# Junk products during the first loads, other load order, five token-row buffers, and router queries made turned

### Which function is being tuned?

```python
n = rms_norm(x, norm_mix_g)
z = n @ w_in
glu_a, glu_b, q_c, c_kv, k_rope, gate_c, gate_m = jnp.split(z, IN_SPLITS, axis=-1)
y_conv = conformer_conv_branch(glu_a, glu_b, ...)      # u = glu_a * sigmoid(glu_b), conv of 31 taps
y_mla = mla_branch(q_c, c_kv, k_rope, ...)
merged = sigmoid(gate_c + b_gate[0]) * y_conv + sigmoid(gate_m + b_gate[1]) * y_mla
h = x + merged @ w_out
return h + peer_ffn(rms_norm(h, norm_ffn_g), peer_w_q, peer_sub_keys, peer_u, peer_v)

# peer_ffn, for a block of 128 tokens
q = (xb @ w_q).reshape(128, 8, 2, 128)
sc = jnp.einsum("thcd,hckd->thck", q, sub_keys)
s1, i1 = lax.top_k(sc[:, :, 0], 16)
s2, i2 = lax.top_k(sc[:, :, 1], 16)
# then the 16 best sums of the 256 pairs, softmax, and the sum over the chosen experts
```

### Which lines change?

- Five products of a 128x128 by a 128x512 tile of ones run on TensorE before the first real ones, into a bank that later work overwrites.
- The first half of weight slot 0 is issued first; only the 8 columns of `vec` with the first gain come before the tokens, and the rest of `vec` after slot 1. TensorE works slot 0 by halves, both parts of the first half before the second half; the column sums of squares move behind the first part of slot 1.
- Token rows go through five buffers instead of three.
- The router's products have weights on the stationary side, in 128-column blocks, as the expert panels do, so the queries come out turned; the transposes, one copy and the `query` tile go, and the key scores follow one step later than their query instead of two.
- On VectorE the scaled gain waits for the second part of `vec`, behind the first two GLU tiles, and the last convolution is cut at tap 18 instead of 22.

```diff
-LAST_CUT = 22
+LAST_CUT = 18
...
+ROWS = 5
+WARM = 5
...
         job(("query", n), [n % 2], "act", S_ROUTER + (2 + n if n < 2 else 2 * n + 1))
         if n:
-            job(("queryT", n - 1), [2 + (n - 1) % 2], "act")
-        if n > 1:
-            job(("keyscore", n - 2), [4 + n % 2], "act")
+            job(("keyscore", n - 1), [4 + (n - 1) % 2], "act")
     for p in range(PANELS):
         job(("hidden", p), [p % 2], "act", S_U + 2 * p + 1)
         if p == 0:
-            job(("queryT", 3), [3], "act")
-            job(("keyscore", 2), [4], "act")
-        if p == 1:
             job(("keyscore", 3), [5], "act")
...
-    xtok = [at(f"xtok{k}", [P, D], kib) for k, kib in enumerate((116, 120, 199))]
+    xtok = [at(f"xtok{k}", [P, D], kib) for k, kib in enumerate((116, 120, 199, 203, 207))]
...
+    warm = at("warm", [P, HALF], 203)
...
         first = ring[:, 0].rearrange("p a b -> p (a b)")
-        load(vec[:], d["vecs"], S["vec_in"])
+        load(first[:, 0:SPLIT], d["wfront"][0, :, 0:SPLIT], S["first_in"])
+        load(vec[:, 0:V_DWB], d["vecs"][:, 0:V_DWB], S["gmix_in"])
         load(xown[:, 0:half], d["xown"][:, 0:half], S["xown_in"][0])
+        load(first[:, SPLIT:2 * SPLIT], d["wfront"][0, :, SPLIT:2 * SPLIT], S["slot_in"][0])
         load(xown[:, half:KC], d["xown"][:, half:KC], S["xown_in"][1])
-        load(first[:, 0:SPLIT], d["wfront"][0, :, 0:SPLIT], S["first_in"])
-        load(first[:, SPLIT:2 * SPLIT], d["wfront"][0, :, SPLIT:2 * SPLIT], S["slot_in"][0])
+        slot(1)
+        load(vec[:, V_DWB:V_COLS], d["vecs"][:, V_DWB:V_COLS], S["vec_in"])
         load(tabs[:], d["tabs"], S["tabs_in"])
-        for s in range(1, 5):
+        for s in range(2, 5):
             slot(s)
...
-                if t >= 3:
-                    sp.wait_ge(S["xsq_ready"], t - 2)
-                load(xtok[t % 3][:], d["xtok"][t], S["xtok_in"][t])
+                if t >= ROWS:
+                    sp.wait_ge(S["xsq_ready"], t - ROWS + 1)
+                load(xtok[t % ROWS][:], d["xtok"][t], S["xtok_in"][t])
...
-        token_rows(0, 3)
+        token_rows(0, ROWS)
         tokens(5, KT)
-        token_rows(3, KT)
+        token_rows(ROWS, KT)
...
-        for t in range(KC):
+        def gated_unit(t, part, c, start):
             w = ring[:, t % RING].rearrange("p a b -> p (a b)").rearrange("p (c n) -> p c n", c=KC)
-            if t == 0:
-                pe.wait_ge(S["first_in"], 16)
-            else:
-                slot_ready(S_GLU + t)
+            return mm(ps[:, t, part * OWN:(part + 1) * OWN], w[:, c, part * P:(part + 1) * P], xgain[:, c, :],
+                      start=start, stop=c == KC - 1, skip_group_check=t == 0)
+        pe.wait_ge(S["warm_ready"], 1)
+        for n in range(WARM):
+            mm(ps[:, KC - 2, :], warm[:, 0:P], warm[:], start=True, stop=True)
+        wait_banks(pe, "glu", 0)
+        pe.wait_ge(S["first_in"], 16)
+        for half in range(2):
+            if half:
+                slot_ready(S_GLU)
+            for part in range(2):
+                for c in range(half * KC // 2, (half + 1) * KC // 2):
+                    if part == 0:
+                        pe.wait_ge(S["xgain_ready"], c + 1)
+                    last = gated_unit(0, part, c, half == 0 and part == 0 and c == 0)
+        used(last)
+        for t in range(1, KC):
+            slot_ready(S_GLU + t)
             wait_banks(pe, "glu", t)
             for part in range(2):
-                if t == 0 and part == 1:
+                if t == 1 and part == 1:
                     pe.wait_ge(S["tabs_in"], 16)
                     pe.wait_ge(S["own_sum"], 3)
                     done(mm(ps[:, KC - 1, 0:OWN], ones, gatedb[:, 0, :], start=True, stop=True))
                 for c in range(KC):
-                    if t == 0 and part == 0:
-                        pe.wait_ge(S["xgain_ready"], c + 1)
-                        if c == KC // 2:
-                            slot_ready(S_GLU)
-                    last = mm(ps[:, t, part * OWN:(part + 1) * OWN], w[:, c, part * P:(part + 1) * P], xgain[:, c, :],
-                              start=c == 0, stop=c == KC - 1)
+                    last = gated_unit(t, part, c, c == 0)
...
-        def first_queries(n):
-            wait_banks(pe, "query", n)
-            w = slot_ready(S_ROUTER + n).rearrange("p (c n) -> p c n", c=4)
-            for c in range(4):
-                if n == 0 and c < 3:
-                    pe.wait_ge(S["xn_ready"], c + 1)
-                elif n == 0:
-                    wait_read(pe, "xT", 0)
-                last = mm(ps[:, n, :], xnT[:, c, :], w[:, c, :], start=c == 0, stop=False)
+        def turned_product(s, tokens, half, bank, order, ready=None):
+            w = slot_ready(s).rearrange("p (c n) -> p c n", c=4)
+            for k, c in order:
+                if ready:
+                    ready(c)
+                last = mm(ps[:, bank, k * P:(k + 1) * P], w[:, c, k * P:(k + 1) * P], tokens[:, 4 * half + c, :],
+                          start=half == 0 and k == 0 and c == 0, stop=half == 1 and c == 3, skip_group_check=True)
             used(last)
-        first_queries(0)
+        by_block = [(k, c) for k in range(4) for c in range(4)]
+        by_chunk = [(k, c) for c in range(4) for k in range(4)]
+        def scaled(c):
+            if c < 3:
+                pe.wait_ge(S["xn_ready"], c + 1)
+            else:
+                wait_read(pe, "xT", 0)
+        wait_banks(pe, "query", 0)
+        turned_product(S_ROUTER, xnT, 0, 0, by_chunk, scaled)
         residual_turned(1)
-        first_queries(1)
-        def query_turned(n):
-            wait_banks(pe, "queryT", n)
+        wait_banks(pe, "query", 1)
+        turned_product(S_ROUTER + 1, xnT, 0, 1, by_block)
+        def key_scores(n):
+            wait_banks(pe, "keyscore", n)
             wait_read(pe, "query", n)
-            turned(2 + n % 2, [query[:, n % 2, k * P:(k + 1) * P] for k in range(4)])
-        def key_scores(n):
-            wait_banks(pe, "keyscore", n)
-            wait_read(pe, "queryT", n)
             for k in range(4):
                 last = mm(ps[:, 4 + n % 2, k * KEYS:(k + 1) * KEYS], queryT[:, n % 2, k, :], keysT[:, 4 * n + k, :], start=True,
                           stop=True)
@@ -690,33 +704,20 @@
                 pe.wait_ge(S["rdiag_ready"], 1)
                 done(mm(ps[:, 6, 0:P], ones, own_rs[:, 0:P], start=True, stop=True))
             if n < 2:
-                whole_chunks(S_ROUTER + 2 + n, xnT, 4, n)
+                turned_product(S_ROUTER + 2 + n, xnT, 1, n, by_block)
             else:
                 wait_banks(pe, "query", n)
-                whole_panel(S_ROUTER + 2 * n, xnT, n % 2)
+                for half in range(2):
+                    turned_product(S_ROUTER + 2 * n + half, xnT, half, n % 2, by_block)
             if n:
-                query_turned(n - 1)
-            if n > 1:
-                key_scores(n - 2)
-        def experts(s, half, bank):
-            w = slot_ready(s).rearrange("p (c n) -> p c n", c=4)
-            for k in range(4):
-                for c in range(4):
-                    last = mm(ps[:, bank, k * P:(k + 1) * P], w[:, c, k * P:(k + 1) * P], xsT[:, 4 * half + c, :],
-                              start=half == 0 and k == 0 and c == 0, stop=half == 1 and c == 3, skip_group_check=True)
-            used(last)
+                key_scores(n - 1)
...
         wait_read(pe, "rstd")
         for p in range(PANELS):
             wait_banks(pe, "hidden", p)
             for half in range(2):
-                experts(S_U + 2 * p + half, half, p % 2)
+                turned_product(S_U + 2 * p + half, xsT, half, p % 2, by_block)
             if p == 0:
-                query_turned(3)
-                key_scores(2)
-            if p == 1:
                 key_scores(3)
...
             wait_job(sc, "query", n)
             if n >= 2:
-                wait_job(sc, "queryT", n - 2)
-            read_out(fn(query[:, n % 2, :], ps[:, n % 2, :], ACT.Copy), "query", n)
+                wait_job(sc, "keyscore", n - 2)
+            read_out(fn(queryT[:, n % 2].rearrange("p a b -> p (a b)"), ps[:, n % 2, :], ACT.Copy), "query", n)
             if n:
-                query_turned(n - 1)
-            if n > 1:
-                key_scores(n - 2)
+                key_scores(n - 1)
...
-        v.wait_ge(S["vec_in"], 16)
+        dv.memset(warm[:], 1.0).then_inc(S["warm_ready"], 1)
+        v.wait_ge(S["gmix_in"], 16)
...
-        dv.tensor_scalar(col(C_KG, LC), vec[:, V_KG:V_KG + LC], SCALE, None, ALU.mult).then_inc(S["kgain_ready"], 1)
...
         for c in range(2):
             normed_glu(c)
+        v.wait_ge(S["vec_in"], 16)
+        dv.tensor_scalar(col(C_KG, LC), vec[:, V_KG:V_KG + LC], SCALE, None, ALU.mult).then_inc(S["kgain_ready"], 1)
```

More of the change, by code:

```diff
@@ L186, in build @@
     probsT = at("probsT", [P, KT, 2 * P], 0)
-    query = at("query", [P, 2, HALF], 8)
     queryT = at("queryT", [P, 2, 4, P], 12)
@@ L275, in build @@
```

(31 more changed lines are left out.)

### What does the profiler show before the change?

The page is one execution under the profiler, slowest core; times in us unless marked ns, Lnnn a source line. Parts: engine busy times, 40 slices in busy tenths (PEclk is TensorE's granted clock), DMA queues, the critical chain, the costliest instruction groups (busy, mean ns, idle before and its releaser), DMA issues.

```text
span 754.1 us, 9371 instructions; the slowest of 8 cores (751.6 to 754.1 us)
## 1 busy us (share of the span) xinstructions
PE 735.1 (97%) x3946; PEld 521.0 (69%) x3946; DVE 275.0 (36%) x731; ACT 150.8 (20%) x250; POOL 21.0 (3%) x23
## 2 busy tenths in 40 slices
PE   4989999999999999999999999999999999999996
PEld 4987674666564459999999999999444444444443
DVE  2794993422001149950016665665700000000002
ACT  3216424426210222000212322322100000000000
POOL 2220200000000000000000000000000000000000
PEclk9999999999999999999999999999999999999999
DMA  8997998000569897899998777777999999999960
GB/s 244 319 331 240 321 333 310 0 1 0 168 169 349 275 299 258 269 302 292 291 304 264 255 276 248 261 272 244 299 304 310 301 312 301 311 300 311 303 215 28
DMA packets 28616, 192.07 MB, mean 255 GB/s; under 512 B 3328, under 2 KB 3584, under 8 KB 6816
## 3 DMA queue, kind: packets, MB, share of 16 engines
q1 hardware_dynamic: 28576, 191.49, 78.6%
HBM read 190.95 MB, written 0.52 MB: 254 GB/s over the span
## 4 chain that ended last, share of the span: by engine, by line
PE 94%; DMA 5%; DVE 0%; SPq 0%; issue 0%; ACT 0%; DVEq 0%
PE ps L707 30%; PE ps L743 29%; PE ps L439 12%; DMA ring<-wfront 5%; PE ps L496 5%; PE ps L603 4%; PE ps L563 4%; PE ps L732 2%; PE ps L564 2%; PE ps L478 1%; PE ps L454 1%; PE ps L587 1%; PE ps L662 1%; PE ps L679 0%; PE ps L536 0%; PE ps L516 0%
## 5 line engine op out<-in xcount | busy, mean ns | idle before, releaser
L707 PE MATMUL ps<-xsT,ring 128*128 128x128 f32 x2048 | 232.8, 275 | 0.0
L707 PEld LDWEIGHTS ps<-xsT,ring 128*128 128x128 f32 x2048 | 230.3, 192 | 0.0
L743 PE MATMUL ps<-ring,hid 128*128 128x512 f32 (+1 forms) x520 | 219.9, 586 | 0.0
L743 PEld LDWEIGHTS ps<-ring,hid 128*128 128x128 f32 x520 | 98.7, 190 | 120.9 <-issue 120.5
L1328 DVE TENSOR_TENSOR h_own<-ps,h_own 128x512 f32<-128x512 f32 x1 | 0.7, 692 | 199.1 <-PE ps L743 199.1
L1067 DVE SCALAR_TENSOR_TENSOR conv<-u,vec,conv 128x128 f32<-128x128 f32 x240 | 65.3, 353 | 0.0
L949 ACT ACTIVATE hid<-ps 128x512 f32<-128x512 f32 x32 | 19.1, 598 | 190.5 <-PE ps L707 190.5
L478 PE MATMUL ps<-xgain,ring 128*128 128x158 f32 x256 | 37.1, 308 | 13.1 <-DMA ring<-wfront 13.1
L478 PEld LDWEIGHTS ps<-xgain,ring 128*128 128x128 f32 x256 | 36.4, 197 | 13.4 <-DMA ring<-wfront 13.3
L1299 DVE TENSOR_TENSOR same<-iota,selT 128x512 f16<-128x512 f16 x32 | 22.1, 689 | 64.8 <-PE ps L732 46.6
L767 ACT ACTIVATE stat<-stat 128x1 f32<-128x1 f32 (+2 forms) x6 | 1.2, 206 | 220.6 <-DVE stat L1031 220.5
(11 more groups left out here) (187 smaller groups left out, 493.9 us busy)
## 6 DMA issues: line engine op xcount, KB each, us to landing
ring<-utab SPq DMA_DIRECT2D x64, 1024.0 KB, 6.4
ring<-vtab SPq DMA_DIRECT2D x64, 1024.0 KB, 6.4
ring<-wfront SPq DMA_DIRECT2D x35, 1024.0 KB, 12.7
xall<-xall SPq DMA_DIRECT2D x8, 512.0 KB, 27.1
xtok<-xtok SPq DMA_DIRECT2D x8, 512.0 KB, 7.4
wkv<-wkv SPq DMA_DIRECT2D x1, 1280.0 KB, 22.6
ring<-wfront SPq DMA_DIRECT2D x2, 512.0 KB, 9.3
wq<-wq SPq DMA_DIRECT2D x1, 1024.0 KB, 30.0
```

The source lines that it names most:

```text
L707: last = mm(ps[:, bank, k * P:(k + 1) * P], w[:, c, k * P:(k + 1) * P], xsT[:, 4 * half + c, :], start=half == 0 and k == 0 and c == 0, st ...
L743: return mm(to, hid[:, a, :], rows[:, first:end], start=start, stop=stop)
```

### How fast was the old version?

| what | value |
|---|---|
| time, median of 3 | 754.86 us (754.51 to 876.07) |
| time of the profiled execution | 755.7 us |
| its span, slowest core | 754.1 us (751.6 to 754.1 over the cores) |
| TensorE busy | 735.1 us, 97% |
| VectorE, ScalarE busy | 275.0 us, 150.8 us |
| granted TensorE clock, mean over the span | 0.999 |
| TensorE waits for a transfer | 13.1 us in 2 waits, the longest 11.1 us, both at the GLU products |
| HBM read | 190.95 MB, 254 GB/s over the span |
| last chain by engine | TensorE 94%, transfers 5% |

### What was predicted before the run?

The prediction took the weight stream to bound the head and TensorE the router. From 754.9 us it subtracted 0.6 (router) and 0.2 (head), with 0 for the buffers, giving about 754.0 us, range 751.8 to 755.4.

### What happened to the run time?

The kernel needs nearly the same time, 0.25% less.

The changed kernel took 0.9975 of the time of the one before (95% interval 0.9963 to 0.9986): about 753.0 us against 754.9, so 1.9 us less.

What follows compares the result with a forecast made beforehand.

Steps and rivals of the forecast that it cites:

- less 0.6 and 0.2: Terms of the forecast's sum: 0.6 us saved net in the router, 0.2 us at the head, counted there as 0 to 0.5.
- The weight stream sets the pace at the head, so what TensorE saves comes back as waits; 0 to 0.5 us.: Head, up to the last GLU slot's load landing at 45.7 us: loads set the pace, so only 0 to 0.5 us saved.
- Junk products save 2 us of slow products, and nearly all comes back as waits for later slots.: Head, first products at half speed: some 2 us saved there, nearly all returned as waits for later weight slots.
- first 16 products: TensorE's start at the head, from 11.05 us: claimed to take 4.25 us where the next 16 take 2.17.
- Five token-row buffers: 0 us.: Token-row loads: five buffers free the issuing queue earlier, but TensorE waits for none of the loads behind it; 0 us.
- The router saves 0.6 us: 1.8 less 1.1.: Router: dropping four groups of transposes saves 1.8 us, 128-column blocks in four slot pairs add 1.1; net 0.6 saved.
- The strongest way to the other side: the last GLU slot comes 2 us later.: Head: cut loads and moved order push the last GLU slot back about 2 us, ending at 756.1 us.

### Why the prediction's range held and its sum was too small

The forecast was 754.0 us in a range of 751.8 to 755.4 (its sum, 754.9 less 0.6 and 0.2, is 754.1), so 0.8 to 0.9 us of gain; the kernel gained 1.9 us, to about 753.0 us. By the mean span and by the profiles the main cause of the gain is the head, that is the new order of the first loads and the junk products, which bring TensorE through the first eight weight slots (the GLU stage) sooner; the router is second. In mean span of a core (from its first to its last instruction, averaged over cores and executions), against the kernel before on the same chip, the whole change brought 2.33 us: the head alone 1.08 us, the router alone 0.72 us, the two together 1.98 us. The remaining 0.35 us came with the new cut of the last convolution (some 0.3 us) and the five token-row buffers (0.1 us or nothing), as far as series on different chips can tell them apart.

The profiles give the same order. Between the slowest cores of before and after, 1.7 us apart, the GLU stage ends 1.10 us sooner and the router takes 0.64 us less. In the mean over the cores, 2.4 us apart, the GLU stage gives 1.03 us, the router 0.64 us, and two waits behind the GLU stage that are gone give 0.9 us.

- **"The weight stream sets the pace at the head, so what TensorE saves comes back as waits; 0 to 0.5 us."** This is the step that failed. The mechanism is there, the size is not. The page and the chain of waits of before were of core 0, the slowest, and on it TensorE did wait for the last slot (2.03 us). On six of eight cores it did not wait for a slot once the first had come: on core 4, 10.77 us to the first product and then 36.9 us of products, TensorE's own pace. There, an earlier or faster start is gained until the stream is reached; the changed kernel reaches it and waited on every core of its first profile, 0.4 to 2.6 us. The GLU stage ended 1.03 us sooner in the mean of the first pair of profiles. On another chip it ended at 47.74 us with the old head, at 46.20 without the junk products but with the new order of loads, and at 46.22 with both (and three row buffers). That is 1.0 to 1.5 us of head, not 0.2; 1.1 to 1.3 us arrive in the mean span (the head alone; head and router together less the router).
- **"Junk products save 2 us of slow products, and nearly all comes back as waits for later slots."** Right, of the junk products. Without them the first 48 matmul instructions took 8.85 us instead of 6.87, and the waits for later slots went, but for 0.44 us on one core. The mean span was then 1.95 us below before, against 2.27 us on the same chip with the junk products (and three row buffers): they bring some 0.3 us. The new order brings about as little on top of them (with the old order and junk products: 1.88 us). Either one alone gives most of the head's gain, since both bring TensorE to the same stream. The "first 16 products" of the forecast are 16 matmul instructions, so 8 products; the 2 us do not depend on the name.
- **"Five token-row buffers: 0 us."** Near what was measured, by luck: with three in the changed kernel the mean span was 2.27 us below before, on a chip where hardly a core waits for what stands behind them. The reason, that TensorE waits for nothing there, was read off core 0 alone. In the same profile of before four other cores waited 0.2 to 1.0 us for the read of the first latent, which waits for the seventh token row. In the profile of the changed kernel this wait is gone; what the buffers did for it there was not measured apart.
- **The moved cut of the convolution had no term in the sum.** It is worth some 0.3 us. In the profile of before TensorE waited 0.4 to 0.5 us for the rotary queries, which VectorE turns behind its taps, on six of eight cores, and not on core 0. With the old cut and the new head it was five of eight; with the whole change, eight taps fewer standing ahead, none. Whether the faster head lengthens this wait is not shown: with the old head on another chip no core had it.
- **"The router saves 0.6 us: 1.8 less 1.1."** Right: 277.73 us from the first router product to the first value product before, 277.09 after, on all cores, and 0.72 us of mean span with the router's change alone.
- **"The strongest way to the other side: the last GLU slot comes 2 us later."** Not seen as a rule. On core 0 the slot landed at 42.04 us instead of 45.71. On core 4 the GLU stage ended 1.6 us later than before. Which core the stream serves last differs from profile to profile.

One thing stays open. The time that counts is that of the slowest core, and there the parts do not add up within what was measured: the head alone gave 1.0001 (0.9988 to 1.0013), the router alone 0.9993 (0.9984 to 1.0002), the whole 0.9975 and, in a second series, 0.9977. The intervals are as wide as the parts. By the head alone, then, the forecast's 0 to 0.5 us is not refuted in the time of the slowest core; it is in the mean span. What the runs do show is that the head widens the spread of the cores (3.3 us between the fastest and the slowest in the mean of its executions, against 1.4 before on the same chip), so that the last core gains less than the mean. In its profile two cores are last, 0.4 us apart: one ended the GLU stage latest (48.47 us), the other ended it at 47.85 us and then lost 1.2 us to the first latent and the rotary queries, the two waits that are gone in the whole change. That the cut and the buffers matter more to the last core than to the mean would fit this, and was not tested.

### What carries over to other kernels?

Read a stage on all cores before calling it bound by its loads: the slowest core's chain shows the slowest core's limit, and here six others had a different one, and waits behind that stage which the slowest did not have. When TensorE runs just behind a stream, two ways to start it sooner are not added but stand in for each other, and each microsecond saved should be followed to the next engine that is only just in time or already late (here VectorE's rotation, for which TensorE waited up to 0.5 us). When parts are worth a microsecond each, the mean over cores tells them apart long before the time of the slowest core does.

### What did the hardware show?

The start at half speed is not seen in the granted clock: every window of the kernel before from 0 to 20 us shows 1.00 there, the level of 2.4 GHz, while 16 matmul instructions took 4.25 us and the next 16 took 2.17. The junk products show the same step; these are the weight loads of TensorE in the changed kernel, core 4, one for each matmul instruction, so two for each product:

```profile
4.18 0.34 PEld L466 LDWEIGHTS ps<-warm 128*128 128x128 f32 x1 [0.52 <-issue]
5.03 0.34 PEld L466 LDWEIGHTS ps<-warm 128*128 128x128 f32 x1 [0.52 <-issue]
5.89 0.24 PEld L466 LDWEIGHTS ps<-warm 128*128 128x128 f32 x1 [0.52 <-issue]
6.37 0.19 PEld L466 LDWEIGHTS ps<-warm 128*128 128x128 f32 x1 [0.24 <-issue]
6.80 0.19 PEld L466 LDWEIGHTS ps<-warm 128*128 128x128 f32 x1 [0.24 <-issue]
```

They stand 0.85 us apart at first and 0.43 us from 6.4 us on, a factor of two, the ratio of 1.2 to 2.4 GHz. Over the idle time of 1.99 us behind them the speed was kept on this core (48 instructions in 6.87 us). In the run with the old order of loads it was lost on the cores that had idled 2.76 and 2.77 us (8.39 and 8.40 us for 48 instructions). The Trainium skill, "TensorE: Matmul & The Clock Gate", Part 1, says of this engine that "the default state is throttled, and activity releases the throttle". The spacing of the instructions in this case agrees with it (0.85 us, then 0.43), the granted clock of the profile does not show it (1.00 throughout).

The last GLU slot, the same bytes in the same place of the queue, landed between 41.0 and 44.6 us on the seven cores of one execution of the changed kernel on which TensorE stood waiting for it. That spread of 3.6 us is larger than the whole gain.
